# One semaphore wait less ahead of the expert weights in a two-layer mixer and expert kernel

## The chip, the cores and the metric

One core of a Trainium2 chip runs the whole program. The metric is the device time of one execution in microseconds (us); lower is better. Engines are named as in the profile: PE (TensorE, with PEld for its weight loads), DVE (VectorE), ACT (ScalarE), POOL (GpSimd), SP (SyncE, which here only issues transfers and waits).

## The reference, cut to what matters

Two layers; each mixes 512 tokens of width 1024 (attention, state space and latent attention, side by side) and then sends them through 16 experts, of which a router picks two per token. In the second layer only the last 256 tokens go through the experts.

```
for i in range(DEPTH):                      # DEPTH = 2
    ...
    gates = einsum(w, one_hot(top2))        # two experts of 16 per token
    for e in range(N_EXPERTS):
        he = silu(h @ w_gate[e]) * (h @ w_up[e])
        y = y + gates[..., e:e + 1] * (he @ w_down[e])
    hx = hx + mod_x[5] * y_x
return rms_norm(hx, final_norm_g)
```

## The kernel before, in words

The change lies in the expert stage, which stands once in each layer. The router gives every token a row number in a buffer `slots` in HBM, where each expert has a stretch of rows. POOL scatters the tokens there (L1987, eight indirect transfers in layer 0, four in layer 1; semaphore `scattered`). The experts are sorted by load, and each has a fixed capacity in rows (128, 96, 64 or 32), which is cut into blocks of at most 64 rows: 24 blocks in layer 0, 20 in layer 1. Two fixed experts come first; the order of the others is known only once the router is done (`order`).

Four engines then run over the blocks, each from a list written out by hand.

- ACT asks for the rows of a block back from `slots` (`load_x`, L1871: two requests of 128 KB for a block of 64 rows, four of 32 KB for one of 32 rows; four buffers, semaphores `x_landed0` to `x_landed3`). It asks for blocks 0 to 3 at once, then copies block 0's turned rows (`copy_x`, L1879), then block 1's, then asks for blocks 4 and 5.
- PE turns the rows (`turn_x`, L445), multiplies with gate and up together (`gate_up`, L888), turns the hidden values, and multiplies with down (`project_down`, L911). Its list begins: turn block 0, turn block 1, gate_up of block 0, turn hidden 0, turn block 2, and then block after block. Every operation takes its turn; gate_up of block 0 stands behind the turn of block 1.
- DVE multiplies the two halves (L1587) and evacuates the result (L1597); ACT stores it (L1902).
- SP asks for the weights, 2 MB each for gate, up and down of an expert (L2111, L2116). There is room for three experts. For every one after the first three it waits until the blocks of the expert three places earlier are through: for gate and up on `gu_done`, for down on `down_done`. SP waits in its list's order, so a down that is held back holds back the next gate and up.

Before the router is done, SP has already asked for gate, up and down of the first expert and for gate and up of the second. The second expert's down goes into the space of the tokens that are being scattered, and the third's gate and up into space that the router works in. So SP waits for the order (L2129), the number of passes (L2130) and the scatter (L2131), then for block 1's rows (L2132), reads the number of passes into a register (L2133, L2134) and asks for the second expert's down; the third expert's gate, up and down follow at once, since their space is free. These four, 8 MB in all, are called the first four weights below; 10 MB have come before them, and 39 requests come after them in each layer.

ACT's requests and SP's go through two queues onto the same 16 DMA engines. After the experts, POOL gathers the results back (L1994), and the next layer, or the output, follows.

Of the kernel before, what the change touches and what calls it, by code (L numbers as in the profile page):

```python
# [16 lines left out]
P = 128  # L17
# [91 lines left out]
def attention_units(layer):  # L109

    return [(kind, t, hh, NCTX if P * t < NCTX else T)
            for t in range(0 if layer == 0 else NCTX // P, TT) for kind in ("da", "ml") for hh in range(DA_H)]
# [7 lines left out]
def capacity(layer, rank):  # L120

    return CAPACITY[layer][rank]


def rank_order(layer):

    heavy, light = list(range(FIXED, HEAVY[layer])), list(range(HEAVY[layer], NE))
    order = list(range(FIXED))
    for r in light:
        order += [r] + heavy[:1]  # L130
        heavy = heavy[1:]
    return order


def expert_blocks(layer):

    return [(o, r, a, min(BLOCK, capacity(layer, r) - a)) for o, r in enumerate(rank_order(layer))
            for a in range(0, capacity(layer, r), BLOCK)]


def blocks_through(layer, place):
    return sum(1 for o, _, _, _ in expert_blocks(layer) if o <= place)
# [10 lines left out]
def last_of_pair(pair):  # L153

    return max(o for o in range(NE) if o % PAIRS == pair)
# [36 lines left out]
def hybrid_dit_kernel(nc, consts, x, c, ctx, c_ctx, norm_mix_g, norm_ffn_g, w_mod, b_mod, w_in, w_out, da_lambda,  # L192
# [3 lines left out]
    with ExitStack() as stack:  # L196
# [5 lines left out]
        def S(name, layer=None):  # L202
            key = name if layer is None else f"{name}_{layer}"
            if key not in sems:
                sems[key] = stack.enter_context(nc.semaphore(key))
            return sems[key]
# [1865 lines left out]
        def _(sp):  # L2072
# [23 lines left out]
            def experts(l):  # L2096
                nb = len(expert_blocks(l))
                gate = exp_w_gate[l].rearrange("e (p k) n -> p e (k n)", k=KT)
                up = exp_w_up[l].rearrange("e (p k) n -> p e (k n)", k=KT)
                down = exp_w_down[l].rearrange("e (h p j) n -> p e h (j n)", h=2, j=2)  # L2100
                passes_left = nc.sync.alloc_register(f"passes_left_{l}")

                with sp.Fori(0, passes_left) as p:
                    def free_place(o):
                        return blocks_through(l, o - PAIRS) + nb if o >= PAIRS else blocks_through(l, last_of_pair(o))

                    def load_gate_up(o, e):

                        sp.wait_ge(S("gu_done", l), p * nb + free_place(o))
                        for i, w in enumerate((gate, up)):  # L2110
                            sp.dma_start(pairs_gu[o % PAIRS][:, i:i + 1, :],  # L2111
                                         w[:, bass.ds(e, 1), :]).then_inc(S(f"gu_landed{o % PAIRS}", l), 16)

                    def load_down(o, e):
                        sp.wait_ge(S("down_done", l), p * nb + free_place(o))
                        sp.dma_start(downs[o % PAIRS].rearrange("p (o h n) -> p o h n", o=1, h=2),  # L2116
                                     down[:, bass.ds(e, 1), :, :]).then_inc(S(f"down_landed{o % PAIRS}", l), 16)

                    for slot in (0, 1):
                        sp.wait_ge(*held[slot])  # L2120
                    load_gate_up(0, 0)

                    sp.wait_ge(S("o_placed"), (units0 * l + len(attention_units(l))) // DA_H)
                    load_down(0, 0)
                    for slot in (2, 3):
                        sp.wait_ge(*held[slot])
                    load_gate_up(1, 1)

                    sp.wait_ge(S("order_ready"), l + 1)  # L2129
                    sp.wait_ge(S("passes_ready"), l + 1)  # L2130
                    sp.wait_ge(S("scattered", l), 32 * (TT - FIRST_T[l]))  # L2131
                    sp.wait_ge(S("x_landed1", l), 16 * (P // expert_blocks(l)[1][3]))  # L2132
                    nc.sync.reg_load(passes_left, passes[0:1, l:l + 1])  # L2133
                    nc.sync.reg_add(passes_left, passes_left, 1)  # L2134
                    load_down(1, 1)
                    for o, r in list(enumerate(rank_order(l)))[FIXED:]:
                        e = nc.sync.value_load(order[0:1, r:r + 1], min_val=0, max_val=NE - 1)
                        load_gate_up(o, e)
                        load_down(o, e)
                n_more = nc.sync.value_load(passes[0:1, l:l + 1], min_val=0, max_val=TT - 1)  # L2140
                for slot in range(RING):
                    done = blocks_through(l, last_of_pair(slot // 2))
                    held[slot] = (S("gu_done", l), n_more * nb + (nb + done))
# [15 lines left out]
            for k in range(ZERO_DMAS):  # L2159
                n = ROWS * DM // (P * ZERO_DMAS * 256)  # L2160
                sp.dma_start(slots.rearrange("(z p r) n -> z p (r n)", z=ZERO_DMAS, p=P)[k].rearrange(
                    "p (r n) -> p r n", n=256), zeros[:, :].unsqueeze(1).to_broadcast([P, n, 256])).then_inc(
                    S("zeros_stored"), 16)
            experts(0)
            for key in after:
                load(ring_at[key], key)
            experts(1)
            for t in (2, 3):
                for half in range(2):
# [27 lines left out]
```

## Time and profile before

| what | us |
|---|---|
| median of three runs | 1428.83 |
| lowest, highest run | 1424.74, 1430.57 |
| profiled execution, its own time | 1431.29 |
| its span, first to last instruction | 1429.5 |
| expert stage of layer 0, first request for rows to last store's landing | about 507.8 to 784.7 |
| expert stage of layer 1, the same | about 1135.9 to 1396.5 |

A row of the timeline gives start and length in us, the engine (a q behind it: its sequencer, which issues), the line, the operation, what it writes and reads, how many were merged, and in brackets how long the engine was idle and what ended that. A row of the transfers gives what was moved, how many, the size of each, and the time from issue to landing, which holds the time in the queue behind earlier transfers. PE's busy time is modelled and can lie over idle moments within an operation.

### The profile page before, as it was taken

The page shows a single profiled execution, that of the slowest core. Times are in us where ns is not written, and L with a number is a line of the kernel's source. Part 1 is how long each engine was busy: PE and PEld are TensorE (multiplying, and loading weights), DVE is VectorE, ACT ScalarE, POOL GpSimd, SP SyncE. Part 2 cuts the span into 40 slices and gives each one's busy share as a digit, 9 for nine tenths or more (in the row PEclk, how much of TensorE's full clock was granted, in tenths as well). Part 3 has the DMA queues.
Part 4 walks back from the last instruction along what each step waited for, and adds up shares of the span by engine and source line. Part 5 has one row for each costly group of instructions (what it writes and reads, how often), then busy time and mean ns, then how long its engine had stood idle before and what let it go on. Part 6 is the DMA issues. An engine that isn't in the chain of part 4 may idle for free.

```text
span 1429.5 us, 15764 instructions
## 1 busy us (share of the span) xinstructions
PE 1155.3 (81%) x5976; PEld 566.9 (40%) x5976; DVE 459.9 (32%) x1107; ACT 265.1 (19%) x588; POOL 122.2 (9%) x107
## 2 busy tenths in 40 slices
PE   4899978888989469999895499977799399985554
PEld 1363433444654223333332347533478233322223
DVE  2321355764742601111111511356762401110013
ACT  1320101223520401111111412100241211100002
POOL 2000031820000100000000200034100100000001
PEclk8899999979899779999998699997579699997776
DMA  9612106739995489999999410005001599999972
GB/s 347 227 64 113 59 0 241 297 132 413 375 354 209 166 311 381 393 396 389 394 418 400 171 51 9 0 23 213 0 1 59 202 374 383 397 410 416 426 322 92
DMA packets 86997, 344.03 MB, mean 241 GB/s; under 512 B 6918, under 2 KB 42187, under 8 KB 64395
## 3 DMA queue, kind: packets, MB, share of 16 engines
q1 hardware_dynamic: 67056, 308.76, 55.6%
q10 hardware_dynamic: 15867, 20.77, 4.3%
q0 software_dynamic: 4000, 13.49, 2.6%
q8 instruction: 48, 0.79, 0.2%
q14 instruction: 26, 0.21, 0.0%
HBM read 300.92 MB, written 42.07 MB: 240 GB/s over the span
## 4 chain that ended last, share of the span: by engine, by line
PE 64%; DMA 17%; DVE 11%; ACT 3%; issue 2%; POOL 1%; ACTq 1%; SPq 1%; POOLq 0%; DVEq 0%
PE ps L888 15%; PE ps L502 12%; DMA ring<-in_exp_w_up 10%; PE ps L911 7%; PE ps L790 6%; PE ps L511 5%; PE ps L445 4%; DMA ring<-in_w_mod 3%; PE ps L467 3%; DMA arena<-in_exp_w_up 2%; PE ps L769 2%; PE ps L687 2%; PE ps L667 2%; PE ps L739 1%; DMA arena<-slots,slot_ids 1%
## 5 line engine op out<-in xcount | busy, mean ns | idle before, releaser
L888 PE MATMUL ps<-ring,arena 128*32 128x256 f32 (+1 forms) x1344 | 198.7, 532 | 44.0 <-DMA ring<-in_exp_w_up 44.0
L445 PE MATMUL ps<-cst,arena 128*128 128x128 f32 x558 | 100.6, 311 | 95.9 <-DMA arena<-slots 37.2
L502 PE MATMUL ps<-u,ring 128*128 128x512 f32 (+1 forms) x416 | 166.9, 561 | 9.8 <-ACT u L1729 4.0
L1587 DVE TENSOR_TENSOR arena<-arena,ps 128x128 f32<-128x128 f32 (+1 forms) x59 | 27.0, 499 | 379.3 <-ACT arena L1885 379.3
L445 PEld LDWEIGHTS ps<-cst,arena 128*128 128x128 f32 x558 | 69.7, 158 | 177.2 <-issue 58.4
L888 PEld LDWEIGHTS ps<-ring,arena 128*32 128x32 f32 (+1 forms) x1344 | 70.6, 136 | 155.2 <-issue 114.7
L502 PEld LDWEIGHTS ps<-u,ring 128*128 128x128 f32 x416 | 79.6, 193 | 94.6 <-issue 89.6
L888 PE MATMUL ps<-arena 128*64 128x512 f32 (+1 forms) x544 | 84.1, 536 | 24.6 <-DMA arena<-in_exp_w_up 24.6
L911 PE MATMUL ps<-arena 128*32 128x256 f32 (+1 forms) x672 | 93.4, 482 | 1.6 <-ACT arena L1894 1.6
L790 PE MATMUL ps<-u,ring 128*128 128x512 f32 (+1 forms) x256 | 85.3, 495 | 2.3 <-DVE h L1421 1.3
L511 PE MATMUL ps<-ring,u 128*128 128x256 f32 (+1 forms) x224 | 76.6, 502 | 7.7 <-DVE arena L1240 7.7
L1885 ACT ACTIVATE arena<-ps 128x256 f32<-128x256 f32 (+1 forms) x44 | 15.3, 348 | 324.0 <-PE ps L888 324.0
L467 PE MATMUL ps<-ring,cond 128*32 128x512 f32 x384 | 54.3, 690 | 16.5 <-DMA ring<-in_w_mod 14.9
L790 PEld LDWEIGHTS ps<-u,ring 128*128 128x128 f32 x256 | 49.5, 195 | 36.4 <-issue 29.7
L1597 DVE COPY arena<-ps 128x512 f32<-128x512 f32 (+1 forms) x44 | 26.4, 601 | 111.0 <-PE ps L911 66.9
L511 PEld LDWEIGHTS ps<-ring,u 128*128 128x128 f32 x224 | 44.3, 200 | 37.6 <-issue 34.2
L1994 POOL DMA_INDIRECT arena<-slots,slot_ids x12 | 12.1, 1011 | 549.4 <-ACTq L1927 546.4
L888 PEld LDWEIGHTS ps<-arena 128*64 128x64 f32 (+1 forms) x544 | 29.3, 135 | 71.9 <-issue 43.3
L1818 ACT ACTIVATE arena<-ps,arena 128x512 f32<-128x512 f32 (+1 forms) x72 | 43.9, 614 | 65.5 <-DVE arena L1340 63.0
L911 PEld LDWEIGHTS ps<-arena 128*32 128x32 f32 (+1 forms) x672 | 33.4, 123 | 56.7 <-issue 50.2
L1339 DVE TENSOR_REDUCE arena<-ps 128x2 f32<-128x1024 f32 (+3 forms) x48 | 39.5, 823 | 37.2 <-PE ps L739 28.7
L769 PE MATMUL ps<-arena 128*128 128x64 f32 x320 | 47.6, 295 | 2.1 <-ACT arena L1829 2.1
(285 smaller groups left out, 1203.3 us busy)
## 6 DMA issues: line engine op xcount, KB each, us to landing
ring<-in_w_mod SPq DMA_DIRECT2D x24, 2048.0 KB, 11.6
ring<-in_exp_w_gate SPq DMA_DIRECT2D x22, 2048.0 KB, 23.3
ring<-in_exp_w_up SPq DMA_DIRECT2D x22, 2048.0 KB, 27.0
arena<-in_exp_w_down SPq DMA_DIRECT2D x22, 2048.0 KB, 21.3
slots<-zeros SPq DMA_DIRECT2D x4, 6144.0 KB, 42.5
arena<-in_exp_w_gate SPq DMA_DIRECT2D x10, 2048.0 KB, 24.0
arena<-in_exp_w_up SPq DMA_DIRECT2D x10, 2048.0 KB, 29.5
u<-in_exp_w_down SPq DMA_DIRECT2D x10, 2048.0 KB, 26.5
```

Of the source, the lines that this page charges most:

```text
L445: return nc.tensor.transpose(dst, src, ident[0:n, 0:n])
L467: last = nc.tensor.matmul(bank[32 * j:32 * j + 32, :], cond[:, k, :], w[:, k2, 512 * j:512 * j + 512], start=(k == 0), stop=(k == 7), tile ...
L502: last = nc.tensor.matmul(bank[row:row + width, 0:T - c0], w[:, k, n:n + width], u[:, k, c0:T], start=(k == 0), stop=(k == KT - 1))
L511: last = nc.tensor.matmul(bank[:, i * width:(i + 1) * width], u[:, k, P * t:P * t + P], w[:, k, n:n + width], start=(k == 0), stop=(k == K ...
L667: last = nc.tensor.matmul(ps[:, 2 + b, :], ones[:, :], ews[i % 2][d][:, 4 * b:4 * b + 4, :].rearrange("p h i -> p (h i)"), start=True, sto ...
L687: last = nc.tensor.matmul(ps[:, 4, 64 * hh:64 * hh + 64], ews[i % 2][d][:, hh, :], xdt_of(i, d)[:, 64 * hh:64 * hh + 64], start=(d == 0 an ...
L769: last = nc.tensor.matmul(ps[:, g % 2, 64 * hh:64 * hh + 64], probs_t[:, n % 2, k, :], v[:, k, 64 * hh:64 * hh + 64], start=(k == 0), stop ...
L790: last = nc.tensor.matmul(bank[:, 0:T - c0], w[:, k, P * m:P * m + P], u[:, k, c0:T], start=(k == 0), stop=(k == KT - 1))
L888: last = nc.tensor.matmul(ps[n * part:n * part + n, 2 + b % 2, 0:2 * width].rearrange("p (s n) -> p s n", s=2), x_k, pair[:, :, a:a + widt ...
L911: last = nc.tensor.matmul(ps[n * part:n * part + n, 6 + b % 2, 0:width], hid_t[:, f % 2, n * (f // 2):n * (f // 2) + n], w[:, f, width * p ...
L1339: link(v.tensor_reduce(mx[:, s, 0:nm], ps[:, pair:pair + nm, 0:nk], AX.X, ALU.max))
L1818: last = a(probs[:, s % 3, m, 0:nk], ps[:, 2 + 2 * (s % 2) + m, 0:nk], ACT.Exp, scale=DA_SCALE if kind == "da" else MLA_SCALE, bias=nb[:, ...
```

## The change

It takes out the wait for block 1's rows; the waits for the order, the passes and the scatter stay. In each layer SP then reads the register and asks for the first four weights as soon as the scatter has landed, at the time at which ACT begins to ask for rows.

```
                     sp.wait_ge(S("order_ready"), l + 1)
                     sp.wait_ge(S("passes_ready"), l + 1)
                     sp.wait_ge(S("scattered", l), 32 * (TT - FIRST_T[l]))
-                    sp.wait_ge(S("x_landed1", l), 16 * (P // expert_blocks(l)[1][3]))
                     nc.sync.reg_load(passes_left, passes[0:1, l:l + 1])
                     nc.sync.reg_add(passes_left, passes_left, 1)
                     load_down(1, 1)
```

## Rows read from the trace of the kernel before

**Rows 1.** The page: span, and the DMA engines' busy tenths in 40 slices.
```profile
span 1429.5 us, 15764 instructions
...
DMA  9612106739995489999999410005001599999972
```

**Rows 2.** Chain that ended last, end of layer 0's expert stage.
```profile
732.13 34.38 DMA ring<-in_exp_w_up
```

**Rows 3.** Chain that ended last, end of layer 1's expert stage.
```profile
1346.82 35.99 DMA ring<-in_exp_w_up
```

**Rows 4.** A down by itself, issued 1078.72.
```profile
arena<-in_exp_w_down SPq DMA_DIRECT2D x1, 2048.0 KB, 7.7
```

**Rows 5.** A gate by itself, issued 467.96.
```profile
ring<-in_exp_w_gate SPq DMA_DIRECT2D x1, 2048.0 KB, 8.6
```

**Rows 6.** SP's own waits (line, what it waited for: us in total, times, longest).
```profile
SPq L2131 <- DMA slots<-arena,slot_ids: 64.2, 2, 38.7
...
SPq L2132 <- DMA arena<-slots: 10.3, 2, 5.3
```

**Rows 7.** Timeline, start of layer 0's expert stage.
```profile
507.85 5.34 ACTq L1871 DMA_DIRECT2D arena<-slots  x8
...
513.36 0.59 ACT L1879 COPY arena<-ps 128x512 f32<-128x512 f32 x1 [21.69 <-PE ps L445]
513.50 0.38 SPq L2116 DMA_DIRECT2D arena<-in_exp_w_down  x1
...
514.00 1.11 PE L445 MATMUL ps<-cst,arena 128*128 128x128 f32 x4 [1.46 <-ACT arena L1879]
...
515.04 9.15 PE L888 MATMUL ps<-ring,arena 128*64 128x512 f32 x32
515.22 0.40 SPq L2111 DMA_DIRECT2D arena<-in_exp_w_up  x1
...
515.71 0.46 SPq L2116 DMA_DIRECT2D u<-in_exp_w_down  x1
```

**Rows 8.** Timeline, start of layer 1's expert stage.
```profile
1135.94 6.81 ACTq L1871 DMA_DIRECT2D arena<-slots  x12
...
1141.16 0.38 SPq L2116 DMA_DIRECT2D arena<-in_exp_w_down  x1
...
1143.56 0.69 PE L445 MATMUL ps<-cst,arena 128*128 128x128 f32 x2 [2.86 <-ACT arena L1879]
```

**Rows 9.** PE's waits, 526 to 701 us.
```profile
PE ps L888 <- DMA arena<-in_exp_w_up: 4.3, 1, 4.3
```

**Rows 10.** Down of the fifth expert in layer 0, issued 570.46 (KB, us to landing).
```profile
arena<-in_exp_w_down SPq DMA_DIRECT2D x1, 2048.0 KB, 9.6
```

**Rows 11.** Line 1871 issued 507.8 to 512.7, eight of 128 KB.
```profile
DMA to landing us min/median/max: 2.6/2.8/2.9
```

**Rows 12.** Line 1871 in layer 1 behind the first down, three of 32 KB.
```profile
L1871 ACTq DMA_DIRECT2D arena<-slots x3: 322/322/373, 1141.4 to 1142.4; - x3
...
DMA to landing us min/median/max: 5.8/6.5/8.3
```

**Rows 13.** Line 1871 in layer 0 behind the first four weights, four of 128 KB.
```profile
L1871 ACTq DMA_DIRECT2D arena<-slots x4: 477/484/509, 515.4 to 517.4; - x4
...
DMA to landing us min/median/max: 7.3/11.7/17.6
```

**Rows 14.** Gate of the fourth expert in layer 1, issued 1158.59.
```profile
ring<-in_exp_w_gate SPq DMA_DIRECT2D x1, 2048.0 KB, 19.1
```

**Rows 15.** A stretch of layer 1: engines' busy us (count), PE clock, DMA share, GB/s.
```profile
1260.00:1290.00 30.00, 20.76 (x106) 7.24 (x106) 2.61 (x4) 2.06 (x6) 0.00 (x0) 0.95 1.01 409
```

**Rows 16.** Line 1871 in layer 1, the nine requests issued 1135.9 to 1140.9.
```profile
DMA to landing us min/median/max: 1.8/2.2/2.9
```

**Rows 17.** Third and fourth of the first four weights of layer 0.
```profile
arena<-in_exp_w_up SPq DMA_DIRECT2D x1, 2048.0 KB, 20.7
u<-in_exp_w_down SPq DMA_DIRECT2D x1, 2048.0 KB, 26.2
```

More of the change, by code:

```diff
@@ L2131, in experts @@
                     sp.wait_ge(S("scattered", l), 32 * (TT - FIRST_T[l]))
-                    sp.wait_ge(S("x_landed1", l), 16 * (P // expert_blocks(l)[1][3]))
                     nc.sync.reg_load(passes_left, passes[0:1, l:l + 1])
```

## The prediction

> **What bounds the kernel now.** I read the page first, then SP's own waits, the timelines of the two starts, the chain that ended last, PE's waits, and last the single transfers from issue to landing.
>
> The page shows two plateaus of busy DMA engines, the 16th to 22nd and the 33rd to 38th slice [rows 1]: the expert stages. The chain closes each with a transfer of weights: the last up of layer 0 is issued at 732.13 and 34.38 us under way, that of layer 1 at 1346.82 and 35.99 us [rows 2, 3]. A 2 MB transfer by itself takes 7.7 to 8.6 us [rows 4, 5], so most of those 34 to 36 us is time behind earlier weights. The end of a stage is thus set by one stream: when it starts, and whether it ever runs dry.
>
> It starts at the removed wait. SP spent 10.3 us on it in all, 5.3 in one layer and so 5.0 in the other [rows 6]; the earlier issue, layer 0's at 513.50 and layer 1's at 1141.16 [rows 7, 8], moves to 508.2 and 1136.2. Nothing else holds SP there: the space of the first four weights is free.
>
> Early in layer 0 PE sets the pace: between 526 and 701 it waits for a transfer once, for 4.3 us [rows 9]. So space for weights is freed at PE's pace, and the stream lives on what has been asked for ahead.
>
> **The change, part by part.**
>
> *The stream starts earlier:* by 5.3 us in layer 0, 5.0 in layer 1. No instruction but the wait goes and none is added; SP has nothing else queued there.
>
> *Can layer 0 use it?* Its tightest place is the down issued at 570.46, which took 9.6 us [rows 10] where one by itself takes 7.7 [rows 4]: the stream had 1.9 us of work left over beyond a request's own time. That request goes when PE has finished a block, whatever the start. If PE is not delayed, an earlier stream runs dry there and keeps 1.9 of the 5.3 us. If PE is delayed by D, that request and all behind it come D later, and the stage ends at D - 1.9 us.
>
> *D: the rows now share the engines with the weights.* In layer 0 the eight requests, from 507.85 on and one per 5.34/8 = 0.67 us [rows 7], each landed within 2.9 us [rows 11]. Now the first down is asked for at 508.2, between block 0's first request and its second (508.6). PE needs that one and block 1's two before gate_up of block 0; its turn of block 1 began at 514.00 [rows 7], held back only by ACT, which was busy issuing until 513.2. How late do these three land? Two places of the trace show rows behind weights.
> - Lower bound: the three requests of layer 1 just behind the first down. The third, issued at 1142.4, landed 8.3 us later, 9.3 after the first's issue [rows 12]. By that, 508.6 + 9.3 = 517.9, D = 3.9. But these are 32 KB each.
> - Upper bound: four of 128 KB behind all four weights. The first landed after 7.3 us, the last (517.4 + 17.6 = 535.0) 19.6 after the first's issue, so one per (19.6 - 7.3)/3 = 4.1 us [rows 13]. By that the third lands 7.3 + 8.2 = 15.5 us on, at 524.1: D = 10.1.
>
> The three have the size of the upper row and the place of the lower one, so I take the middle, D = 7.0. Below both lies D = 0, a rival. Layer 0: 7.0 - 1.9 = **5.1 us later** (2.0 to 8.2). Block 2's rows, turned only after gate_up of block 0 (9.15 us, [rows 7]), land in that time and add nothing.
>
> *Layer 1's stream has more left over.* Its tightest early request, the gate issued at 1158.59, took 19.1 us [rows 14] against 8.6 by itself [rows 5]: 10.5 us. The start moves 5.0 us, but the stream must carry rows that used to move before it: of 2 x 128, 4 x 32, 2 x 128 and 4 x 32 KB all but the first request and the last three, which ran beside it already, 544 KB; at some 409 GB/s [rows 15] that is 1.4 us. Net gain 3.6, which stands while PE's delay stays under 10.5 - 3.6 = 6.9 us. Here one request of 128 KB and four of 32 KB lie behind the down, issued from 1136.6. By [rows 12], 9.3 for three and (9.3 - 5.8)/2 = 1.75 for each of two more make 12.8 us: 1149.4 against 1143.56 [rows 8], a delay of 5.8. With 7.3 for the large one [rows 13] and four of 1.75 it is 14.3: 7.3. If each of the four cost 4.1, it would be 16.7 and the layer 6.2 us later; the sizes speak for 5.8. PE idles 30 - 20.8 = 9.2 us from 1260 to 1290 [rows 15], which takes up the delay plus the gain. Layer 1: **3.6 us earlier** (bounds 5.0 earlier to 6.2 later).
>
> *Sum:* 5.1 - 3.6 = 1.5 us later. The profiled execution (1431.29, of which 1.8 lie around its span of 1429.5) stands 2.5 above the median of the runs, 1428.83. I put the sum on the median: **1430.3 us**. About 0.5%, 7.1 us, is what a measurement of this kernel can tell from no change.
>
> **The rivals.**
>
> *The rows are not hurt.* ACT's requests go out first and land as they did in 2.9 us; D = 0. For it: the nine requests of layer 1 ahead of the down were not slowed, the last of them issued at 1140.9, 0.3 us before it [rows 16]. Against it: the three right behind it were [rows 12]. Price: 1.9 in layer 0 and 3.6 to 5.0 in layer 1: 5.5 to 7.0 us faster, 1422 to 1423. If layer 0's stream did not run dry either, both waits would come off whole, 10.3 us: 1418.5, against which [rows 10] stands. The Trainium skill, "DMA: Bandwidth & Descriptors" (section "Rules for kernel authors"), advises issuing a transfer early and waiting on it late, which is what the change does; taken alone the rule would give those 10.3 us.
>
> *The queues take turns by whole transfers* (the slower side). If a request for rows waits for a whole 2 MB each time, block 1's second request, the third behind the down, goes with the third weight, which landed (515.22 + 20.7) - 513.50 = 22.4 us after the first's issue [rows 7, 17]: 508.2 + 22.4 = 530.6, D = 16.6, layer 0 14.7 later. In layer 1 the fifth request outlasts all four, 28.4 us by layer 0's rows (515.71 + 26.2 - 513.50): 1136.2 + 28.4 = 1164.6, a delay of 21.0, which is 14.1 over 6.9: 10.5 later. Together 25 us: 1454. It decides from about 3 us a turn if small requests cost one too: layer 0's third lands 7.3 + 6 = 13.3 us on, 6.0 later in sum, layer 1's fifth 7.3 + 12 = 19.3 us on, 1.8 later, together 7.8. Against it: the four of [rows 13] would have landed after about 7, 13, 19 and 25 us, a median of 16; it is 11.7. The Trainium skill, the same page, section "Queues, rings and completion order", has each DMA engine go round the queues by packets of many descriptors; with a packet as large as a request's share this rival follows from it.
>
> *Another wait stands in its place.* If SP is held at the same time by the register read or by room in the queue, nothing moves: 1428.8. The four issues of [rows 7], 2.2 us apart in all, and the free space speak against.
>
> **How the numbers follow.** The forecast (layer 0 later by 2 to 8, layer 1 earlier by 5 to later by 1) has a chance of 0.68; 0.03 of it ends as faster and 0.06 as slower, by the runs' scatter of 1424.74 to 1430.57 and the far bounds. Unhurt rows have 0.15, of which 0.05 ends over 7.1 us faster; turns of over 3 us 0.10, slower; another wait 0.07, no change. Faster 0.08, same 0.76, slower 0.16. The range goes from the unhurt rows' 7.0 us (1422) to 8.2 later in layer 0 with 1 later in layer 1 (1438); whole transfers and the far ends stay out.
>
> **What would show it.** Right: the first down at about 508.2 and 1136.2; PE's turn of block 1 at about 521 and 1149 to 1151; in layer 0 a short hole in the DMA share between 535 and 580 and the last up landing some 5 us later after the scatter; in layer 1 no hole, and the last up some 3.6 earlier after the scatter. Wrong: block 1's rows within 4 us of their issue; or rows that land only as each weight does; or a stream in layer 0 that never runs dry although PE is late, so that the early start is kept.

## The result, and the profile after

The changed kernel takes 1438.59 us (median of 4; 1438.33 to 1438.90) against 1429.70 for the kernel before on the same chip: ratio 1.0058, interval 1.0037 to 1.0079. That is 8.9 us slower, just beyond the 0.5% named in the prediction. The profiled execution took 1438.33, its span grew from 1429.5 to 1436.5.

SP's waits after, as in [rows 6]:

```profile
SPq L2116 <- PE ps L911: 301.7, 26, 16.2
...
SPq L2111 <- PE ps L888: 102.7, 11, 29.3
...
SPq L2131 <- DMA slots<-arena,slot_ids: 64.2, 2, 38.7
```

The wait on line 2132 is gone; the scatter's is as long as before. But SP now waits up to 29.3 us for PE at a gate.

The timeline of layer 0's start, against [rows 7], and of layer 1's, against [rows 8]:

```profile
504.55 5.44 ACTq L1871 DMA_DIRECT2D arena<-slots  x8
504.89 0.38 SPq L2116 DMA_DIRECT2D arena<-in_exp_w_down  x1
...
512.83 1.12 PE L445 MATMUL ps<-cst,arena 128*128 128x128 f32 x4 [26.04 <-DMA arena<-slots]
514.06 0.59 ACT L1879 COPY arena<-ps 128x512 f32<-128x512 f32 x1 [25.67 <-PE ps L445]
519.05 1.11 PE L445 MATMUL ps<-cst,arena 128*128 128x128 f32 x4 [5.10 <-DMA arena<-slots]
520.09 8.43 PE L888 MATMUL ps<-ring,arena 128*64 128x512 f32 x32
...
1142.88 7.07 ACTq L1871 DMA_DIRECT2D arena<-slots  x12
1143.01 0.38 SPq L2116 DMA_DIRECT2D arena<-in_exp_w_down  x1
...
1157.95 0.69 PE L445 MATMUL ps<-cst,arena 128*128 128x128 f32 x2 [5.49 <-DMA arena<-slots]
1158.57 8.34 PE L888 MATMUL ps<-ring,arena 128*64 128x512 f32 x32
```

Count from ACT's first request for rows, since the two executions reach this point at different times. The first down goes 0.34 us after it (5.65 before) in layer 0 and 0.13 (5.22) in layer 1. PE's turn of block 1 starts after 14.50 us instead of 6.15, and after 15.07 instead of 7.62: 8.4 and 7.5 us late. Both times PE stands idle until rows land.

The chain closes the two stages as before, with an up ([rows 2, 3]):

```profile
737.75 33.18 DMA ring<-in_exp_w_up
...
1353.21 35.92 DMA ring<-in_exp_w_up
```

It lands 266.4 us after the first request for rows in layer 0, 258.7 before: **7.7 later**. In layer 1 it is 246.3 against 246.9: **0.6 earlier**. Together 7.1, the 7.0 by which the span grew.

Single transfers, issued at 538.14, 574.78, 1172.70 and 1185.61:

```profile
ring<-in_exp_w_gate SPq DMA_DIRECT2D x1, 2048.0 KB, 7.5
...
arena<-in_exp_w_down SPq DMA_DIRECT2D x1, 2048.0 KB, 10.5
...
ring<-in_exp_w_gate SPq DMA_DIRECT2D x1, 2048.0 KB, 8.3
...
arena<-in_exp_w_down SPq DMA_DIRECT2D x1, 2048.0 KB, 9.8
```

The first and third are gates of the fourth expert, and take what a gate takes by itself [rows 5]: the stream has run dry in both layers. The first answers to a request that took 15.2 us before; the third, 19.1 [rows 14]. The second is the place of [rows 10], the fourth is the down that follows the third.

The breaks can be seen in the packets. From 534.0 to 539.0 us in layer 0, and from 1171.0 to 1173.6 in layer 1, SP's queue (q1) moves none; in layer 1 ACT's (q10) is the only queue listed:

```profile
q10 hardware_dynamic: 151, 0.23, 36.9%
```

The whole breaks are 5.2 and 2.7 us long. In the kernel before, the stream has no such break in either layer once it has started. So layer 1's time adds up: the stream starts 5.1 us earlier, has 2.7 us more without a packet, and moves for 1.8 us longer, which leaves 0.6.

### The profile page after: what moved, and what is told of

Same layout as the page of the kernel before. It is cut to its first block, busy times and chain, and to the rows that moved or that the text cites. A ratio compares the mean times of both kernels' runs of the same rounds, so it can differ in the third digit from the quotient of the medians.

```text
span 1436.5 us, 15762 instructions
## 1 busy us (share of the span) xinstructions
PE 1153.4 (80%) x5976; PEld 566.6 (39%) x5976; DVE 459.4 (32%) x1107; ACT 264.7 (18%) x588; POOL 122.0 (8%) x107
## 4 chain that ended last, share of the span: by engine, by line
PE 63%; DMA 18%; DVE 11%; ACT 3%; issue 2%; POOL 1%; SPq 1%; ACTq 1%; POOLq 0%; DVEq 0%
PE ps L888 15%; PE ps L502 12%; DMA ring<-in_exp_w_up 9%; PE ps L911 7%; PE ps L790 6%; PE ps L511 5%; PE ps L445 4%; DMA ring<-in_w_mod 3%; PE ps L467 2%; DMA arena<-in_exp_w_up 2%; PE ps L769 2%; PE ps L687 2%; DMA arena<-slots 2%; PE ps L667 2%; PE ps L739 1%
```

## The experiments

In the table everything is us after ACT's first request for rows, from each kernel's profile: the first down, the start of gate_up of block 1, and the landing of the last up, for layer 0 / layer 1. "Block 1" is the second block of the first expert. The expectations count from the landing of the scatter, some 0.3 to 0.4 us earlier.

| kernel | first down | gate_up of block 1 | last up lands | ratio to before (interval) |
|---|---|---|---|---|
| before | 5.7 / 5.2 | 18.3 / 18.8 | 258.7 / 246.9 | 1 |
| changed | 0.3 / 0.1 | 25.9 / 26.0 | 266.4 / 246.3 | 1.0058 (1.0037 to 1.0079) |
| layer 0 alone | 0.3 / 5.0 | 25.7 / 18.8 | 265.6 / 246.3 | 1.0060 (1.0033 to 1.0087) |
| layer 1 alone | 5.4 / 0.1 | 17.4 / 25.8 | 257.2 / 246.1 | 1.0018 (0.9990 to 1.0046) |
| PE's order | 0.3 / 0.1 | 25.0 / 24.7 | 266.6 / 246.6 | 1.0065 (1.0032 to 1.0097) |
| PE held back | 5.6 / 5.0 | 24.2 / 25.7 | 263.8 / 246.3 | 1.0038 (1.0014 to 1.0062) |
| asked ahead | 3.3 / 3.8 | 17.5 / 19.0 | 258.1 / 245.8 | 0.9996 (0.9974 to 1.0018) |
| small pieces | 0.3 / 0.1 | 23.6 / 22.5 | 263.5 / 245.7 | 1.0026 (1.0001 to 1.0051) |
| late stream | 12.7 / 14.2 | 18.3 / 19.7 | 261.2 / 251.8 | 1.0052 (1.0026 to 1.0078) |
| reordered | 3.3 / 3.8 | 16.4 / 16.7 | 257.6 / 246.3 | 0.9995 (0.9968 to 1.0021) |
| rows later | 0.3 / 0.1 | 21.1 / 21.2 | 262.3 / 243.5 | 1.0003 (0.9974 to 1.0032) |
| mixed | 3.3 / 0.1 | 15.2 / 21.2 | 257.0 / 243.5 | 0.9977 (0.9950 to 1.0004) |

An unchanged layer 0 reads 258.7 and 257.2, an unchanged layer 1 246.9 and 246.3: differences under 1.5 and 0.6 us say nothing.

One thing can be read down the columns. In every kernel but "late stream", layer 0's last up lands 239.6 to 241.8 us after gate_up of block 1 starts, wherever that start lies between 15.2 and 25.9: layer 0 follows PE. In layer 1 the same difference goes from 220.3 to 229.6 in these kernels.

**Which layer loses.** The wait stays in one layer.

```
+                    if l == 1:    # the other kernel: l == 0
                         sp.wait_ge(S("x_landed1", l), ...)
```

Layer 0 alone: 

> The wait is gone in layer 0 alone. Theory (block 1's rows come late behind the weights, PE starts late, and layer 0's stream has nothing left over at PE's pace): PE's turn of block 1 some 8 us later after the scatter, the last up of layer 0 some 7.7 us later after the scatter, the kernel 7 to 9 us slower than before, layer 1 as before. Rival (the loss is made where the change acts twice or in the stretch between the layers): clearly under 6 us. Rival (PE's delay is made up for by later idle time of PE, the loss comes from layer 1): 0.

Layer 1 alone: 

> The wait is gone in layer 1 alone. Theory (layer 1's stream has some 9 us left over, so that its earlier start and PE's delay of 7.5 nearly cancel): last up of layer 1 0 to 1.5 us earlier after the scatter, the kernel within 2 us of before. Rival (the loss of the changed kernel is layer 1's): 5 us or more slower. My forecast's own figure for this layer was 3.6 us earlier.

The last ups, of layer 0 without the wait (its first request for rows at 512.07) and of layer 1 without it (1135.29), from the chains of the two kernels:

```profile
743.06 34.57 DMA ring<-in_exp_w_up
```

```profile
1345.34 36.08 DMA ring<-in_exp_w_up
```

The first lands at 777.6, 265.6 us on, 6.9 later than before, and this kernel is as slow as the changed one. The second lands 246.1 on, within what an unchanged layer shows. The loss is layer 0's, and layer 1 gains nothing.

**PE held back alone.** The kernel before, wait kept; PE does gate_up of block 0 twice.

```
-                        for k in range(KT):
+                        for k in list(range(KT)) * (2 if b == 0 else 1):
```

> The kernel before, wait kept, and PE computes gate_up of block 0 twice in each layer, which holds PE back by some 7 us and leaves rows and weights alone. Theory (layer 0's stream is led by PE and has at most 2 us left over, layer 1's has 9 or more): layer 0's last up 5 to 7 us later after the scatter, layer 1's last up unmoved (0 to 1): the kernel 5 to 8 us slower. Rival (PE's delay is absorbed by the idle time it has later in either layer): 0 to 1 us.

PE in layer 0, and the last ups of both layers:

```profile
517.74 15.12 PE L888 MATMUL ps<-ring,arena 128*64 128x512 f32 x64
...
534.78 7.09 PE L888 MATMUL ps<-ring,arena 128*64 128x512 f32 x32
```

```profile
740.05 34.32 DMA ring<-in_exp_w_up
...
1354.12 35.77 DMA ring<-in_exp_w_up
```

Gate_up of block 1 starts 6.0 us late in layer 0 and 6.9 in layer 1. Layer 0 ends 5.2 us later, layer 1 no later. So PE's lateness by itself, with rows and weights left alone, costs layer 0 nearly as much as it is late, and layer 1 absorbs it where the stream starts at its old time. The rival falls.

**The stream started later.** SP waits for block 5's rows too.

```
-                    sp.wait_ge(S("x_landed1", l), 16 * (P // expert_blocks(l)[1][3]))
+                    sp.wait_ge(S("x_landed1", l), sum(16 * (P // expert_blocks(l)[b][3]) for b in (1, 5)))
```

> The kernel before, and SP waits for block 5's rows as well: the weights start later by some 5 us in each layer, PE's start is not touched. Theory (where PE is not late, the end of the stage follows the start of the stream, less the rows that now move ahead of it): last up some 3 to 4.5 us later after the scatter in each layer, the kernel 6 to 9 us slower. Rival (the stream's start does not set the end in layer 1, which is why the early start gave nothing there): layer 1's last up within 1 us of before.

The first down came 7.0 and 9.0 us later, not 5. Layer 1's last up lands 4.9 us later, layer 0's 2.5. No more of the 7 and 9 us comes through because the stream itself takes less time from the first down to the last up, 248.5 us against 253.0 in layer 0 and 237.6 against 241.7 in layer 1. That rows which had moved before it are the reason is likely, but was not tried apart. The stream's start does set layer 1's end when it is late; the rival falls. That an earlier one gave nothing goes with the break of 2.7 us shown above, at which the stream had to wait for PE.

**The order of PE's list.** The changed kernel, with gate_up of block 0 ahead of the turn of block 1.

```
                     turn_x(0)
-                    turn_x(1)
                     gate_up(0)
+                    turn_x(1)
```

> The changed kernel, and PE's list begins turn 0, gate_up 0, turn 1 instead of turn 0, turn 1, gate_up 0. Theory (PE's delay is the wait for block 1's rows, because the turn of block 1 stands ahead of gate_up of block 0): gate_up of block 0 starts when block 0's second request has landed and is copied, some 10.5 us after the scatter in layer 0 (16.0 in the changed kernel, 7.5 before), so 3 us late instead of 8.4; layer 0 some 3 us later than before, layer 1 some 2 to 3.6 earlier: the kernel within 2 us of before, some 8 us faster than the changed one. Rival (the weights' traffic beside the rows itself costs the time, whatever PE does first): as slow as the changed kernel, 7 to 9 us slower than before.

The expectation missed: this kernel is as slow as the changed one. The timeline of layer 0 (first request 505.61) shows why:

```profile
516.03 9.32 PE L888 MATMUL ps<-ring,arena 128*64 128x512 f32 x32 [0.75 <-ACT arena L1879]
525.28 0.66 PE L445 MATMUL ps<-cst,arena 128*128 128x128 f32 x4
526.04 0.59 ACT L1879 COPY arena<-ps 128x512 f32<-128x512 f32 x1 [10.07 <-PE ps L445]
526.22 2.42 ACTq L1871 DMA_DIRECT2D arena<-slots  x4
528.75 0.38 ACT L1885 ACTIVATE arena<-ps 128x256 f32<-128x256 f32 x1 [2.12 <-issue]
529.82 0.88 PE L445 MATMUL ps<-cst,arena 128*128 128x128 f32 x6 [3.89 <-DVE arena L1587]
```

Gate_up of block 0 did start 10.4 us after the first request, 5.1 earlier than in the changed kernel. But ACT's list puts the copy of block 1 and four requests for rows, 2.42 us of issuing, ahead of silu of block 0, so that PE idled 3.9 us and gate_up of block 1 came at 25.0. Rival and theory are not told apart by the time of this kernel; one late item had been replaced by the next in another engine's list. Hence the next run, which puts both lists right:

```
 PE:  turn 0, gate_up 0, turn 1, turn hidden 0, gate_up 1, turn 2
 ACT: ask 0, 1, 2; copy 0; ask 3, 4; silu 0; copy 1; copy hidden 0; ask 5
```

> The changed kernel, with nothing that reads block 1's and block 2's rows left ahead of the work of the block before: PE does gate_up 0, turn 1, turn hidden 0, gate_up 1, turn 2; ACT copies block 0 between its requests, does silu 0 ahead of the copy of block 1, and asks for block 5 after that. Theory (the changed kernel loses what PE is late at gate_up of block 1, and that lateness comes from the lists): gate_up of block 1 in layer 0 some 21.7 us after the scatter (26.3 in the changed kernel, 18.7 before), layer 0's last up some 262 after the scatter (266.7 in the changed kernel, 257.5 to 259.0 where the layer is unchanged), layer 1's 245 to 247; the kernel 2 to 5 us slower than before, some 4 to 6 faster than the changed one. Rival (the weights' early traffic costs the time in another way): layer 0's last up as in the changed kernel, 265 or later, although gate_up of block 1 is early.

PE in layer 0 (first request 504.89), and the last ups:

```profile
515.15 9.37 PE L888 MATMUL ps<-ring,arena 128*64 128x512 f32 x32 [0.75 <-ACT arena L1880]
...
526.01 4.51 PE L888 MATMUL ps<-ring,arena 128*64 128x512 f32 x20
```

```profile
732.99 34.23 DMA ring<-in_exp_w_up
...
1343.94 36.03 DMA ring<-in_exp_w_up
```

Gate_up of block 1 is now 2.8 us late in layer 0 and 2.4 in layer 1. Layer 0 ends 3.7 us later than before, layer 1 3.4 earlier (2.8 against its other reading). The weights go just as early as in the changed kernel, so their early traffic alone is not what costs layer 0 its 7.7 us; what is left of the loss is PE's 2.8 us, within the scatter. In layer 1 the early start is worth 3 us as soon as PE is not too late to use it: SP's queue has no break there now. From the first down to the last up layer 1's stream takes 243.4 us, against 246.1 in the changed kernel and 241.7 before. The lists by themselves do not give those 3 us: "reordered", below, starts gate_up of block 1 earlier still, with its weights only 1.4 us earlier than before, and ends layer 1 at 246.3. The whole kernel came out level with before, better than the 2 to 5 us expected, within its interval.

**Rows asked for ahead of the weights.** ACT raises a semaphore when it has issued the requests of blocks 0 and 1; SP waits for that.

```
+                        if b == 1:
+                            act.sem_inc(S("x_asked", l), 1)
...
-                    sp.wait_ge(S("x_landed1", l), ...)
+                    sp.wait_ge(S("x_asked", l), 1)
```

> SP waits neither for block 1's rows to land nor for nothing: ACT tells it when the requests of blocks 0 and 1 have been issued, so that they lie ahead of the weights; the first down goes some 3.6 us after the scatter (6.0 and 5.6 before, 0.7 and 0.5 in the changed kernel). Theory (only rows asked for behind the weights are late): blocks 0 and 1 land as before, gate_up of block 0 within 0.5 us of before in both layers; layer 0's last up 1 us earlier to 1 later after the scatter (PE leads), layer 1's 0 to 2 us earlier; the kernel within 3 us of before. Rival (any weights running beside the rows hold them up, also rows asked for earlier): gate_up of block 0 over 3 us late.

Gate_up of block 0 starts 7.3 and 8.6 us after the first request, 7.2 and 8.2 before; the weights go 2.3 and 1.4 us earlier than before. Rows that are asked for ahead are not held up; the rival falls. The kernel's time is that of before.

**How rows and weights share the engines.** The changed kernel, the first four weights in pieces of 4 KB (and so in requests of 512 KB and 1 MB).

```
+                        width = SLOT // (4 if o == 2 else 1)
                         for i, w in enumerate((gate, up)):
+                            for c in range(0, SLOT, width):
...
+                        width = SLOT // (4 if o in (1, 2) else 2)
```

> The changed kernel, with the first four weights of each layer asked for in pieces: gate and up in four requests of 512 KB with 4 KB in a row, down in two of 1 MB with 4 KB in a row, instead of 16 KB and 8 KB in a row. Theory (on each DMA engine a row's piece of 2 KB takes turns with one piece of weights, so a row waits in proportion to that piece's size): block 1's rows in layer 0 land some 9 to 11 us after the scatter instead of 14.7, gate_up of block 0 at 10 to 12 instead of 15.9, layer 0's last up some 4 us earlier than in the changed kernel, the kernel 3 to 6 us faster than the changed one. Rival (a request of rows waits for a whole request of weights, or for bytes moved, whatever the piece): rows as in the changed kernel, within 1.5 us, and the kernel 7 to 9 us slower than before.

Packets by queue (q1 SP's, q10 ACT's), first of the changed kernel, from 507 to 509 and from 514 to 519 us, then of this one, from 513 to 515.5 and from 518 to 523:

```profile
q1 hardware_dynamic: 86, 0.70, 94.6%
...
q1 hardware_dynamic: 109, 1.79, 94.6%
q10 hardware_dynamic: 106, 0.16, 9.3%
```

```profile
q1 hardware_dynamic: 169, 0.69, 88.6%
...
q1 hardware_dynamic: 277, 1.07, 71.7%
q10 hardware_dynamic: 274, 0.45, 31.6%
```

Two things are to be seen. Once both queues run, they move as many packets each: 109 and 106, 277 and 274. A packet of weights is some 1.79 MB/109 = 16 KB or 1.07/277 = 4 KB, and takes 0.946 x 16 x 5/109 = 0.69 us of one of the 16 engines or 0.717 x 16 x 5/277 = 0.21; so rows get 0.16 MB in 5 us beside the one and 0.45 MB beside the other. And in the first stretch ACT's queue has no packet at all, though ACT asked for block 0's second half at 505.27, and at 511.4 here. That gap of over 2 us is there with small pieces too. So block 0 lands no sooner, block 1 2.8 us sooner (11.9 against 14.7 after the scatter; 9 to 11 was expected), gate_up of block 1 is 2.3 us earlier, layer 0's last up 2.9 earlier than in the changed kernel. The theory holds for the sharing; it had left out the gap. Layer 1's end moves little, though PE is less late there too: with the small pieces its stream takes 245.6 us from the first down to the last up, without a break, 2.2 more than in "rows later".

**Versions meant to be faster.** The first takes "asked ahead" together with PE's and ACT's lists changed so that block 0 is copied and multiplied sooner.

> Meant to be faster than both: ACT tells SP when the requests of blocks 0 and 1 are issued; PE does gate_up of block 0 ahead of the turn of block 1; ACT copies block 0 as soon as it is turned, between its requests, and asks for blocks 4 and 5 around silu of block 0. Theory: gate_up of block 0 some 6 us after the scatter (7.5 before) in layer 0 and some 6 to 7 in layer 1 (8.6), layer 0's last up 1 to 2 us earlier, layer 1's 1 to 2.5 us earlier, the kernel 2 to 4 us faster than before, which is less than its runs scatter. Rival (rows of blocks 2 and 3, asked for behind the weights, now hold up PE): gate_up of block 1 later than before, and the kernel slower by 2 us or more.

Gate_up of block 1 came 1.9 and 2.1 us earlier than before, the last ups 1.1 and 0.6; both lie within what unchanged layers show, and the ratio is 0.9995. The second takes the lists of "rows later", waits for the requests in layer 0, and leaves the wait out in layer 1:

> Meant to be faster than both: the lists of PE and ACT as in the run before this one in both layers; in layer 0 SP waits until ACT has issued the requests of blocks 0 and 1, in layer 1 it goes as soon as the scatter has landed. Theory (layer 0 is led by PE and wants its rows first; layer 1 is led by the stream and wants it early, as long as PE is under some 7 us late): layer 0's gate_up of block 1 some 16.5 us after the scatter and its last up some 258 (257.5 to 259.0 unchanged); layer 1's last up some 244 (246.6 to 247.2 unchanged); the kernel 3 to 5 us faster than before, 0.2 to 0.35%. Rival (the 3 us that layer 1 gained in the last run are its scatter): layer 1's last up at 246.5 or later, the kernel within 1.5 us of before.

Layer 1's last up again lands at 243.5, so its 3 us are not scatter. Medians are 1427.29 against 1431.11, ratio 0.9977; the interval ends at 1.0004, so that a gain is likely but not clear of no change.

## Why the prediction held where it did, and which steps missed

The prediction put the sum at 1.5 us later; measured are 8.9 between medians and 7.0 between spans. Its mechanism held in outline: weights asked for early make the rows late, the rows make PE late, and the stream runs dry. But in both layers it put the time that the stream had left over too high. Layer 0 came out 2.6 us worse than said and layer 1 3.0, both to the same side, and the time 0.6 us above its range. That it came so near was owed to the width of the range, not to the sum.

*The stream starts earlier: right.* 5.3 and 5.1 us measured, 5.3 and 5.0 said.

*PE is late because rows share the engines with the weights: right, its size a little short.* 7.0 and 5.8 were said for the turn of block 1, 8.4 and 7.5 measured; layer 0's lies inside its bounds of 3.9 and 10.1. The lower bound had been taken from requests of 32 KB; the runs put the delay together from a gap of over 2 us and one packet of weights per packet of rows. In layer 0 gate_up of block 0 then took 8.43 us instead of 9.15, which leaves 7.6 of the 8.4 at gate_up of block 1.

*Layer 0 keeps 1.9 us: the step that failed there.* The request at the tightest place was compared with a down by itself, 7.7 us. In the changed kernel it too comes upon an empty queue, and takes 10.5, more than the 9.6 of [rows 10], so nothing was left over. It was not alone on the engines; while it was under way SP's queue moved 0.9 MB beyond its 2.1, of the gate asked for 1.2 us behind it, and ACT's queue 0.29 MB:

```profile
q1 hardware_dynamic: 328, 3.01, 82.4%
q10 hardware_dynamic: 176, 0.29, 8.7%
```

Which of the two slowed it more was not tried apart. PE's lateness at gate_up of block 1, 7.6 us, comes through as 7.7; said was 7.0 - 1.9 = 5.1.

*Layer 1 gains 3.6 while PE is under 6.9 us late: the gain was right, the condition was not met and was drawn too wide; this step failed too.* With PE 2.4 us late it gained 2.8 to 3.4 ("rows later" and "mixed"). With PE 7.2 us late, just beyond the stated point, nothing of it was left that stands clear of the scatter. By the prediction's own rule 7.2 against 10.5 would still have left 3.3. (The rows that now move beside the stream, put at 1.4 us, made it move for 1.7 to 1.8 us longer.) The gate at 1158.59 did pass that much earlier; the tightest request was the down after it. Before, it took

```profile
arena<-in_exp_w_down SPq DMA_DIRECT2D x1, 2048.0 KB, 18.5
```

After, it took 9.8, issued 7.2 us later; 7.2 - 8.7 = 1.5 us earlier is all that passed there. Of the 9.8 us only 1.9 were spent behind the up before it (issued at 1173.13, landed 14.4 later); the other 7.9 are about what a down takes by itself, 7.7 [rows 4]. In the kernel before, where the queue held more, the same down landed 5.6 us behind its up. At this place the nearly empty queue thus went with a loss of 2.3 us, though SP's packets never stopped; how much of it is the rows beside was not tried apart.

*The rivals.* Rows not hurt: no. Another wait in its place: no, SP went at once. Turns by whole transfers: no, by the packet counts; the turn of block 1 in layer 0 was 8.4 us late, not 16.6. The Trainium skill ("DMA: Bandwidth & Descriptors", section "Queues, rings and completion order") says that each engine goes round its queues packet by packet. The trace agrees that the two queues take turns, 109 packets against 106; these counts alone do not tell how many packets of the profile make one turn. The Trainium skill's advice, on the same page, to issue a transfer early (section "Rules for kernel authors"), taken alone, would have given 10.3 us by the prediction's sum; here layer 0 lost 7.7 by it, and layer 1 gained 3 only after the lists of PE and ACT had been changed.

*What would show it.* The hole in layer 0's stream is there, from 533.9 to 539.1, and ends with the gate issued at 538.14; the last up is 7.7 instead of some 5 later. In layer 1 no hole had been forecast; there is one of 2.7 us from 1171.0.

## What to carry to other kernels

A bulk transfer that is started early takes its turns from small requests that something urgent waits for; what counts is which of the two leads the stage from there on. Here the same early start cost the layer led by PE 7.7 us, and gave the layer led by its weights 3 us only once PE was no longer over 7 us late. Ordering costs less than waiting: a semaphore raised when the urgent requests have been issued, not when they have landed, kept them unhurt (the kernel's time did not change by it). When the slack of a queue is read from a trace, take as a request's own time one that ran at the same place in the same company, 9.8 to 10.5 us here, not the 7.7 of one that ran alone; and after moving a late item, read the next engine's list for what it will be late for instead.

## What the runs showed of the hardware that had not been expected

A request of ACT's issued 0.4 us after SP's first 2 MB transfer has no packet for over 2 us (ACT's queue is absent from 507 to 509 us), whether the weights go in pieces of 8 or of 4 KB, and lands 7.5 us after its issue. The one issued 0.3 us ahead of the transfer in layer 0 landed after 2.8, one issued 0.1 us ahead in layer 1 after 6.3:

```profile
arena<-slots ACTq DMA_DIRECT2D x1, 128.0 KB, 6.3
```

Being first by so little is no protection. What makes the gap was not tried.
